# Squares of the transposed input in place of a second, token-major load of x; small tables computed on GpSimd; the first slabs and the first x tile loaded by halves

## The chip, the cores and the metric

One Trainium2 chip, 8 cores, one program on all of them with other data. Each core computes 128 of the 1024 output rows (tokens); nothing is exchanged between cores. The metric is the device time of the slowest core in microseconds (us).

## What is computed

The reference is one residual block with two mixers. Cut to what matters here:

```python
h = rms_norm(x, pre_norm_w)            # x * rsqrt(mean(x*x, over 1024 channels) + eps) * w
z = h @ w_in + b_in                    # q k v f_logit gate_a x_r gate_r mg_a mg_r
y_a = forgetting_attention(q, k, v, log_sigmoid(f_logit))
y_a = (y_a * silu(gate_a)) @ w_branch_a
xc = causal_depthwise_conv(x_r, conv_w, conv_b)
r, i = sigmoid(xc @ rg_wa + rg_ba), sigmoid(xc @ rg_wx + rg_bx)   # 16 blocks of 64
y_r = rg_lru(xc, r, i, rg_lambda)      # a = exp(-8 r softplus(-lambda)); h_t = a h_{t-1} + sqrt(1-a^2) i x
y_r = (y_r * silu(gate_r)) @ w_branch_r
m = sigmoid(mg_a) * y_a + sigmoid(mg_r) * y_r
x = x + rms_norm(m @ w_out, post_norm_w)
```

All tensors are float32, the batch is 1, the sequence 1024 tokens, the width 1024.

## The kernel before

Every core holds its own 128 tokens last in a window of 1024 tokens (tokens ahead of the sequence are padding), and computes keys, values and the recurrence for the whole window, queries and gates for its own 128 tokens.

**Products.** Float32 operands are split in two parts: `hi`, a copy in a shorter format that ScalarE writes, and `lo = x - hi`, which VectorE computes. TensorE then makes three passes (hi·hi, lo·hi, hi·lo). `tile_part(name, i, dst, k0, k1)` makes one 128-channel tile of the input projection for all 1024 tokens: for each of 8 input tiles kt, three passes by two halves of 512 columns, into a pair of PSUM banks (`ps_a`, `ps_b`). `first_values(t)` does the first 4 heads' values and the forget logits for token tile t (8 kt by three passes of 272 columns).

**Weights** come as slabs of 128x1024, in the order in which they are used, through a ring of 7 raw buffers `w_lo_f` (SyncE issues; slab n waits until slab n-7 was used) into `w_hi` (6 buffers, ScalarE's `hi_until(n)`, L413) and `w_lo` (in place, VectorE's `lo_until(n)`, L748).

**The input** is transposed on the host (`xt`: channel on the partitions). It is loaded tile by tile into `h_lo_f`; ScalarE's `h_high(kt)` (L461) writes `h_hi` times the pre-norm weight, VectorE's `h_low(kt)` (L793) overwrites the raw tile with `h_lo`. The norm's factor 1/rms is applied behind the products: rows of it (`rv`, one value per token on the free axis) multiply what leaves PSUM. For the sums of squares the same window is loaded a second time, token-major, into eight buffers that are free so early (`x_sb`), and `x_squares(t)` (L457) squares a tile on ScalarE with an accumulated row sum. From the 8 sums come `st8` (mean, root, reciprocal), a copy over 128 columns (`rstd_cols`, L1001), 8 transposes on TensorE (L1352) and `rv` (L1005).

**Order.** Each engine's program is written out by hand, with semaphores between engines; an engine works strictly in that order. At the start: SyncE issues slab 0, x tile 0, slab 1, x tiles 1 to 7, slabs 2 to 4 (the first values' weights), the 8 token-major tiles of x (L322), then slabs 5 on. The small parameters (`small`, semaphore `s_prm`) come on ScalarE's queue. TensorE does kt by kt the tile `xr` 0 and the tile `k` 0, then `first_values(0..2)`, the transposes of `rstd_cols`, `first_values(3..7)`, the gate products `gates(0, 0)`, the queries' first chunk, the transposes of the forget gates, tile `k` 1 and so on: seven more head pairs and channel tiles in one pattern, then the output products. VectorE computes, between `lo_until(4)` and the wait for the sums of squares (L997), two groups of small tables with 8 to 24 columns: softplus of the recurrence's parameter as a series (`rgk`, L961 to L978), first used in `decay_tanh(0)`, and the convolution's bias and edge corrections (`conv_c`, `tapb`, `fix`, L984 to L993), first used in `conv_first(0)` and `conv_heads(0)`.

GpSimd makes constants, issues the gate weights (L362), the keys' other halves (L366, L367) and the forget rows (L372, L382, L384).

## Time and profile before

| | before |
|---|---|
| median of 3 runs | 475.58 us (474.19 to 476.79) |
| profiled execution, its own time | 474.09 us |
| span of its slowest core (core 3), first to last instruction | 472.3 us |
| spans of the 8 cores | 467.7 to 472.3 us |
| TensorE busy | 445.9 us, 94% |
| VectorE, ScalarE, GpSimd busy | 340.8, 299.2, 31.4 us |
| moved by DMA | 62.79 MB |

The span leaves out what lies around the first and last instruction (474.09 - 472.3 = 1.8 us). Times below are microseconds from the span's start. TensorE is the engine that is nearly always busy; the other engines' idle time matters only where TensorE waits for them.

### The profile page before, as it was taken

Reading aid. Unit: us, or ns where it says so; the run is one execution under the profiler, and the core shown is the slowest. Engines: PE = TensorE matmul, PEld = TensorE weight load, DVE = VectorE, ACT = ScalarE, POOL = GpSimd, SP = SyncE. Lnnn points to the kernel's source line nnn. Section 1 sums busy time; section 2 is a strip of 40 time slices with the busy share of each in tenths; the row PEclk is TensorE's granted clock in tenths of the full one; section 3 lists DMA queues with packets and bytes.
Section 4 is the critical chain, followed back from the end, with each engine's and each line's share of the span. In section 5 each row is a group of like instructions: output and inputs, shape, how many; then the busy total and the mean of one; then the engine's idle time right before and its main releaser. Section 6 shows DMA issues by size and latency. Waiting matters only on the chain. (4 is left out here: it accounts for less than half of the span.)

```text
span 472.3 us, 5690 instructions; the slowest of 8 cores (467.7 to 472.3 us)
## 1 busy us (share of the span) xinstructions
PE 445.9 (94%) x2138; PEld 360.2 (76%) x2138; DVE 340.8 (72%) x430; ACT 299.2 (63%) x369; POOL 31.4 (7%) x64
## 2 busy tenths in 40 slices
PE   0998989999989999999999999999999999979995
PEld 0788977788868878887888888888888888855561
DVE  4873786879699577886679757978679666878722
ACT  3766387765975596747955684549664866497121
POOL 1000010211000010000100010001000100000000
...
DMA packets 18491, 62.79 MB, mean 133 GB/s; under 512 B 2752, under 2 KB 2880, under 8 KB 18464
## 3 DMA queue, kind: packets, MB, share of 16 engines
...
q8 instruction: 17, 0.28, 0.2%
q10 hardware_dynamic: 144, 0.09, 0.1%
...
## 5 line engine op out<-in xcount | busy, mean ns | idle before, releaser
L748 DVE TENSOR_TENSOR w_lo<-w_lo_f,w_hi 128x1024 fp32r<-128x1024 f32 (+2 forms) x70 | 83.2, 1206 | 24.1 <-ACT w_hi L413 23.9
L413 ACT ACTIVATE w_hi<-w_lo_f 128x1024 fp32r<-128x1024 f32 (+2 forms) x70 | 72.0, 1042 | 19.3 <-PE ps_b L1216 8.1
L1216 PE MATMUL ps_b<-h_hi,w_hi 128*128 128x512 f32 x224 | 71.7, 402 | 0.8 <-DVE w_lo L748 0.8
L1216 PE MATMUL ps_b<-h_hi,w_lo 128*128 128x512 f32 x224 | 70.1, 394 | 0.0
L1216 PE MATMUL ps_b<-h_lo,w_hi 128*128 128x512 f32 x224 | 69.4, 391 | 0.0
L1216 PE MATMUL ps_a<-h_hi,w_hi 128*128 128x512 f32 x128 | 40.7, 399 | 11.1 <-ACT h_hi L461 11.1
L1216 PEld LDWEIGHTS ps_b<-h_hi,w_lo 128*128 128x128 f32 x224 | 42.6, 190 | 9.2
L1216 PEld LDWEIGHTS ps_b<-h_lo,w_hi 128*128 128x128 f32 x224 | 42.5, 190 | 9.3
L1216 PEld LDWEIGHTS ps_b<-h_hi,w_hi 128*128 128x128 f32 x224 | 41.0, 191 | 9.1 <-issue 1.3
L1216 PE MATMUL ps_a<-h_hi,w_lo 128*128 128x512 f32 x128 | 40.0, 394 | 0.0
L1216 PE MATMUL ps_a<-h_lo,w_hi 128*128 128x512 f32 x128 | 39.9, 393 | 0.0
L1216 PEld LDWEIGHTS ps_a<-h_hi,w_hi 128*128 128x128 f32 x128 | 23.8, 191 | 15.5 <-issue 11.1
L1230 PE MATMUL ps_a<-w_hi,h_hi 128*128 128x512 f32 x80 | 31.4, 392 | 0.3 <-DVE w_lo L748 0.3
L831 DVE SCALAR_TENSOR_TENSOR xc<-xpad,small,xc 128x1024 f32<-128x1024 f32 x24 | 30.8, 1284 | 0.8
L1232 PE MATMUL ps_a<-w_hi,h_lo 128*128 128x512 f32 x80 | 31.2, 390 | 0.0
L1231 PE MATMUL ps_a<-w_lo,h_hi 128*128 128x512 f32 x80 | 31.2, 390 | 0.0
L1216 PEld LDWEIGHTS ps_a<-h_hi,w_lo 128*128 128x128 f32 x128 | 24.3, 190 | 5.2
L1216 PEld LDWEIGHTS ps_a<-h_lo,w_hi 128*128 128x128 f32 x128 | 24.3, 190 | 5.2
L865 DVE SCALAR_TENSOR_TENSOR xc_lo_f<-xc_hi_f,xc_lo_f 128x1024 f32<-128x1024 f32 x8 | 9.8, 1224 | 23.3 <-ACT xc_hi_f L530 23.3
L853 DVE SCALAR_TENSOR_TENSOR k_lo<-i_t,small,k_hi 64x1024 fp32r<-64x1024 f32 x16 | 20.5, 1279 | 7.7 <-ACT k_hi L482 7.4
L546 ACT ACTIVATE p_t<-ps_x 128x512 fp32r<-128x512 f32 x32 | 17.5, 596 | 13.1 <-PE ps_x L1297 12.7
L482 ACT ACTIVATE k_hi<-i_t,small 64x1024 fp32r<-64x1024 f32 x16 | 18.3, 1145 | 9.5 <-DVE i_t L845 9.3
...
## 6 DMA issues: line engine op xcount, KB each, us to landing
...
xc<-in_x SPq DMA_DIRECT2D x2, 512.0 KB, 16.3
...
w_lo_f<-in_slabs SPq DMA_DIRECT2D x2, 408.0 KB, 16.3
```

The lines of the kernel that those rows point to most:

```text
L413: nc.scalar.activation(w_hi[:, s % RING_HI, 0:width(m)], w_lo_f[:, m % RING_LO, 0:width(m)], ACT.Copy).then_inc(s_whi, 1)
L482: nc.scalar.activation(k_hi[rows, h, :], kk[rows, :], ACT.Identity, bias=par("k", i, rows)).then_inc(s_khi, 1)
L546: nc.scalar.activation(p_t[:, 4 * g:4 * g + 4, 0, :], four(turned_bank(g)), ACT.Copy).then_inc(s_phi, 1)
L748: nc.vector.tensor_tensor(w_lo[:, m % RING_LO, 0:width(m)], w_lo_f[:, m % RING_LO, 0:width(m)], w_hi[:, s % RING_HI, 0:width(m)].bitcast(f ...
L831: nc.vector.scalar_tensor_tensor(xc[:, :], xpad[:, j:j + SEQ], par(f"tap{j}", i), xc[:, :], ALU.mult, ALU.add).then_inc(s_conv, 1)
L853: nc.vector.scalar_tensor_tensor(k_lo[rows, h, :], kk[rows, :], par("k", i, rows), k_hi[rows, h, :].bitcast(f32), ALU.add, ALU.subtract).t ...
L865: nc.vector.scalar_tensor_tensor(s_t, a_t, 1.0, s_t, ALU.add, ALU.mult).then_inc(s_rg, 1)
L1216: last = mm(dst[:, b * BANK:(b + 1) * BANK], w[:, cols], h[:, kt, b * BANK:(b + 1) * BANK], start=(kt == 0 and p == 0), stop=(kt == KT - 1 ...
L1230: mm(dst, h_hi[:, kt, OWN], whi[:, cols], start=(kt == 0), stop=False)
L1231: mm(dst, h_hi[:, kt, OWN], wlo[:, cols], start=False, stop=False)
L1232: last = mm(dst, h_lo[:, kt, OWN], whi[:, cols], start=False, stop=(kt == KT - 1))
```

## The change

Four parts.

1. The token-major load of x is gone (8 DMAs of 512 KB; only a core's own 128 rows are still loaded at the end). `x_squared(kt)` squares the transposed tile on ScalarE into the buffers that held the token-major tiles (now `sq`); `squares_added(kt)` sums the eight squares on VectorE into `sq[0]`; 8 transposes on TensorE turn that sum into `ps_s`, and a reduction on VectorE gives the 8 sums of squares. `h_low(kt)` waits for `x_squared(kt)`, as it overwrites the raw tile.
2. The small tables are computed on GpSimd, each instruction waiting for the one before it: 16 in `conv_tables`, behind the wait for `small` and ahead of the gate weights' DMAs, and 21 in `softplus_tables`, ahead of the keys' other halves. Of the softplus, |x| and max(-x, 0) go to ScalarE, three steps stay on VectorE.
3. Slabs 0 and 1 and x tile 0 are loaded and split in halves of 512 columns. SyncE's order becomes slab 0 first half, x tile 0 first and second half, slab 1 first half, x tile 1, the slabs' second halves, x tiles 2 to 7, slabs 2 on. ScalarE, VectorE and TensorE follow; TensorE takes in each kt the two passes that need `h_hi` for both tiles, then the pass with `h_lo` for both.
4. The order around `first_values` is written anew: four tiles instead of three stand ahead of the transposes of `rstd_cols`; the eight new transposes stand in the middle of `first_values(1)`; ScalarE loads the table for the root ahead of time; VectorE's and ScalarE's steps of the first convolution, keys and slabs 5 to 8 change places, and in the second head pair slab `gr` + 1 and `xr_evacuate(1)` change places.

The new semaphore `s_sq` ("x_squared") is bound again further down to the one that the decay's root used before ("sqrt_ready"), so that one semaphore counts the eight squares and, later, the roots.

```diff
-        x_sb = [i_t[:, :], xc_lo_f[:, :], xc_hi_f[:, :], probs[:, :], p_flat[:, 0:SEQ], p_flat[:, SEQ:2 * SEQ], xc[:, :], xpad[:, PAD:]]
+        sq = [i_t[:, :], xc_lo_f[:, :], xc_hi_f[:, :], probs[:, :], p_flat[:, 0:SEQ], p_flat[:, SEQ:2 * SEQ], xc[:, :], xpad[:, PAD:]]
...
+        s_sq, s_acc, s_aturn, s_tab, s_warm = sem("x_squared"), sem("squares_added"), sem("squares_turned"), sem("tables"), sem("sqrt_set")
...
+                load_half(0, 0, s_first_in[0])
+                sy.dma_start(h_lo_f[:, 0, 0:BANK], xt[0][:, 0:BANK]).then_inc(s_xt0, 16)
+                sy.dma_start(h_lo_f[:, 0, BANK:], xt[0][:, BANK:]).then_inc(s_xt[0], 16)
+                load_half(1, 0, s_first_in[1])
+                for kt in range(1, KT):
                     sy.dma_start(h_lo_f[:, kt, :], xt[kt]).then_inc(s_xt[kt], 16)
-                    if kt == 0:
-                        load(1)
-                for n in range(2, 5):
-                    load(n)
-                for t in range(TT):
-                    sy.dma_start(x_sb[t], x[t]).then_inc(s_x[t], 16)
-                for n in range(5, RING):
+                    if kt == 1:
+                        for n in range(2):
+                            load_half(n, 1, w_in_sem[n])
+                for n in range(2, RING):
...
-                sy.dma_start(x_own, x[TT - 1]).then_inc(s_fin_in, 16)
+                sy.dma_start(x_own, x).then_inc(s_fin_in, 16)
...
+                def table(ins):
+                    tabs[0] += 1
+                    ins.then_inc(s_tab, 1)
+                    pool.wait_ge(s_tab, tabs[0])
...
+                def conv_tables():
+                    pool.wait_ge(s_prm, 16)
+                    xr_bias = prm[:, R_PRM["xr"], :]
+                    table(nc.gpsimd.tensor_tensor(sp[:, 0, :], tap(0), tap(1), ALU.add))
...
+                    for i in range(CT):
+                        table(nc.gpsimd.tensor_tensor(fix[:, i, :, :], tapb[:, i, :].unsqueeze(1).to_broadcast([P, TT, PAD]), heads, ALU.mult))
...
+                def softplus_tables():
+                    pool.wait_ge(s_sp, 3)
+                    pool.wait_ge(s_pro, 3)
+                    table(nc.gpsimd.tensor_tensor(sp[:, 3, :], sp[:, 1, :], sp[:, 1, :], ALU.mult))
+                    table(nc.gpsimd.tensor_scalar(sp[:, 4, :], sp[:, 3, :], 1.0 / 17, 1.0 / 15, ALU.mult, ALU.add))
+                    for k in (13, 11, 9, 7, 5, 3, 1):
+                        table(nc.gpsimd.tensor_tensor(sp[:, 4, :], sp[:, 4, :], sp[:, 3, :], ALU.mult))
+                        table(nc.gpsimd.tensor_scalar(sp[:, 4, :], sp[:, 4, :], 1.0 / k, None, ALU.add))
...
+                conv_tables()
                 pool.wait_ge(s_xt[KT - 1], 16)
                 gate_weights(0)
                 pool.dma_start(c_d[2], pad_mask.to_broadcast([HEADS, SEQ])).then_inc(s_padm, 16)
-                pool.wait_ge(s_ss, TT)
+                pool.wait_ge(s_acc, KT - 1)
                 nc.gpsimd.memset(f_2, 1.0).then_inc(s_fones, 1)
+                softplus_tables()
                 keys_other_half(0)
...
-                def x_squares(t):
-                    act.wait_ge(s_x[t], 16)
-                    if t:
-                        act.wait_ge(s_ss, t)
-                    nc.scalar.activation(k_hi[:, 0, :], x_sb[t], ACT.Square, accum_out=st8[:, 0, t:t + 1]).then_inc(s_ss, 1)
+                def first_hi(n, b):
+                    cols = slice(b * BANK, (b + 1) * BANK)
+                    act.wait_ge(w_in_sem[n] if b else s_first_in[n], 16)
+                    nc.scalar.activation(w_hi[:, n, cols], w_lo_f[:, n, cols], ACT.Copy).then_inc(s_whi if b else s_first_hi, 1)
+                    done[0] += b
+                def x_squared(kt):
+                    nc.scalar.activation(sq[kt], h_lo_f[:, kt, :], ACT.Square).then_inc(s_sq, 1)
                 def h_high(kt):
                     act.wait_ge(s_xt[kt], 16)
-                    nc.scalar.activation(h_hi[:, kt, :], h_lo_f[:, kt, :], ACT.Copy, scale=par("pre", kt)).then_inc(s_hhi, 1)
+                    cols = slice(0 if kt else BANK, SEQ)
+                    nc.scalar.activation(h_hi[:, kt, cols], h_lo_f[:, kt, cols], ACT.Copy, scale=par("pre", kt)).then_inc(s_hhi, 1)
...
+                def h_high_first():
+                    act.wait_ge(s_prm, 16)
+                    act.wait_ge(s_xt0, 16)
+                    nc.scalar.activation(h_hi[:, 0, 0:BANK], h_lo_f[:, 0, 0:BANK], ACT.Copy, scale=par("pre", 0)).then_inc(s_h0, 1)
...
+                    act.wait_ge(s_tab, N_TABLES)
...
-                act.wait_ge(s_prm, 16)
-                hi_until(0)
+                first_hi(0, 0)
+                h_high_first()
                 h_high(0)
-                hi_until(1)
-                for kt in range(1, KT):
+                first_hi(1, 0)
+                x_squared(0)
+                h_high(1)
+                x_squared(1)
+                first_hi(0, 1)
+                first_hi(1, 1)
+                for kt in range(2, KT):
                     h_high(kt)
+                    x_squared(kt)
                 hi_until(4)
-                act.wait_ge(s_pro, 2)
+                act.wait_ge(s_tab, 16)
+                nc.scalar.activation(sp[:, 1, :], prm[:, R_PRM["lam"], :], ACT.Abs).then_inc(s_sp, 1)
+                nc.scalar.activation(sp[:, 2, :], prm[:, R_PRM["lam"], :], ACT.Relu, scale=-1.0).then_inc(s_sp, 1)
+                act.wait_ge(s_sp, 2)
                 nc.scalar.activation(sp[:, 0, :], sp[:, 1, :], ACT.Exp, scale=-1.0).then_inc(s_sp, 1)
-                for t in range(TT):
-                    x_squares(t)
+                nc.scalar.activation(st8[:, 1, TT:TT + 1], st8[:, 0, TT:TT + 1], ACT.Sqrt).then_inc(s_warm, 1)
                 act.wait_ge(s_var, 1)
...
                 first_values_hi(2)
+                first_values_hi(3)
                 conv_first(0)
-                first_values_hi(3)
                 gate_weights_hi(0)
+                hi_until(5)
+                first_values_hi(4)
+                hi_until(6)
+                first_values_hi(5)
+                conv_hi(0)
                 keys_hi(0)
-                conv_hi(0)
-                first_values_hi(4)
-                hi_until(5)
-                first_values_hi(5)
-                hi_until(6)
                 first_values_hi(6)
                 hi_until(7)
                 first_values_hi(7)
...
+                def squares_added(kt):
+                    dve.wait_ge(s_sq, kt + 1)
+                    if kt > 1:
+                        dve.wait_ge(s_acc, kt - 1)
+                    nc.vector.tensor_tensor(sq[0], sq[0], sq[kt], ALU.add).then_inc(s_acc, 1)
                 def h_low(kt):
                     dve.wait_ge(s_hhi, kt + 1)
+                    dve.wait_ge(s_sq, kt + 1)
                     nc.vector.scalar_tensor_tensor(h_lo[:, kt, :], h_lo_f[:, kt, :], par("pre", kt), h_hi[:, kt, :].bitcast(f32),
                                                    ALU.mult, ALU.subtract).then_inc(s_hlo, 1)
...
+                first_lo(0, 0)
+                first_lo(1, 0)
+                h_low(0)
                 dve.wait_ge(s_prm, 16)
-                lo_until(0)
-                h_low(0)
-                lo_until(1)
-                for kt in range(1, KT):
+                h_low(1)
+                first_lo(0, 1)
+                first_lo(1, 1)
+                for kt in range(2, KT):
                     h_low(kt)
-                    if kt == 1:
-                        seq(nc.vector.tensor_scalar(sp[:, 2, :], prm[:, R_PRM["lam"], :], -1.0, None, ALU.mult))
-                        seq(nc.vector.tensor_tensor(sp[:, 1, :], sp[:, 2, :], prm[:, R_PRM["lam"], :], ALU.max))
+                    squares_added(kt - 1)
                 lo_until(4)
-
-                dve.wait_ge(s_sp, 1)
+                squares_added(KT - 1)
+                dve.wait_ge(s_sp, 3)
...
+                dve.wait_ge(s_aturn, 1)
+                nc.vector.tensor_reduce(st8[:, 0, 0:TT], ps_s[:, :].rearrange("p (t c) -> p t c", c=P), AX.X, ALU.add).then_inc(s_ss, 1)
+                dve.wait_ge(s_ss, 1)
...
+                first_values_lo(2)
+                first_values_lo(3)
                 dve.wait_ge(s_rturn, 1)
                 nc.vector.tensor_tensor(four(rv[:, :]), four(ps_x[:, :]), valid.unsqueeze(2).to_broadcast([P, TT, P]), ALU.mult).then_inc(s_rv, 1)
                 dve.wait_ge(s_rv, 1)
                 xr_evacuate(0)
-                first_values_lo(2)
+                keys_scaled(0)
                 conv_heads(0)
                 conv(0, 1)
-                first_values_lo(3)
                 conv(0, 2)
                 conv(0, 3)
-                keys_scaled(0)
+                first_values_lo(4)
+                first_values_lo(5)
+                gate_weights_lo(0)
                 conv_lo(0)
-                gate_weights_lo(0)
-                first_values_lo(4)
                 lo_until(5)
-                first_values_lo(5)
+                first_values_lo(6)
                 lo_until(6)
-                first_values_lo(6)
+                first_values_lo(7)
                 lo_until(7)
-                first_values_lo(7)
                 lo_until(LAST["q", 0])
-                keys_lo(0)
+                keys_lo(0, (0,))
                 forget_logs()
...
+                    if i == 0 and kt_first(k0):
+                        pe.wait_ge(s_first_lo, n + 1)
+                        whi, wlo = w_hi[:, n, :], w_lo[:, n, :]
+                    else:
+                        whi, wlo = slab(n)
...
-                    tile_part("xr", 0, ps_a, kt, kt + 1)
-                    tile_part("k", 0, ps_b, kt, kt + 1)
+                    for passes in ((0, 1), (2,)):
+                        tile_part("xr", 0, ps_a, kt, kt + 1, passes)
+                        tile_part("k", 0, ps_b, kt, kt + 1, passes)
                 pe.wait_ge(s_const, 6)
-                for t in range(3):
-                    first_values(t)
+                first_values(0)
+                first_values(1, 0, KT // 2)
+                pe.wait_ge(s_acc, KT - 1)
+                for t in range(TT):
+                    last = nc.tensor.transpose(ps_s[:, t * P:(t + 1) * P], sq[0][:, t * P:(t + 1) * P], ident[:, :])
+                last.then_inc(s_aturn, 1)
+                first_values(1, KT // 2, KT)
+                pe.wait_ge(s_ss, 1)
+                first_values(2)
+                first_values(3)
                 pe.wait_ge(s_rcols, 1)
                 pe.wait_ge(s_v0lo, 2)
                 for t in range(TT):
                     last = nc.tensor.transpose(ps_x[:, t * P:(t + 1) * P], rstd_cols[:, t, :], ident[:, :])
                 last.then_inc(s_rturn, 1)
-                for t in range(3, TT):
+                for t in range(4, TT):
```

VectorE at the start, before (`h_lo` is the transposed input's lower part, `w_lo` a slab's, `sp` a small table):

```order
L748 TENSOR_TENSOR w_lo<-w_lo_f_50,w_hi 128x1024
L793 SCALAR_TENSOR_TENSOR h_lo<-h_lo_f_49,small,h_hi 128x1024
L748 TENSOR_TENSOR w_lo<-w_lo_f_50,w_hi 128x1024
L793 SCALAR_TENSOR_TENSOR h_lo<-h_lo_f_49,small,h_hi 128x1024
L961 TENSOR_SCALAR sp<-small 128x8
L962 TENSOR_TENSOR sp<-sp,small 128x8
L793 SCALAR_TENSOR_TENSOR h_lo<-h_lo_f_49,small,h_hi 128x1024 x6
L748 TENSOR_TENSOR w_lo<-w_lo_f_50,w_hi 128x816 x2
L748 TENSOR_TENSOR w_lo<-w_lo_f_50,w_hi 128x544
```

and now, from the third `h_low` on (`i_t` holds the growing sum):

```order
L876 SCALAR_TENSOR_TENSOR h_lo<-h_lo_f_49,small,h_hi 128x1024
L871 TENSOR_TENSOR i_t<-i_t,xc_lo_f_53 128x1024
L876 SCALAR_TENSOR_TENSOR h_lo<-h_lo_f_49,small,h_hi 128x1024
L871 TENSOR_TENSOR i_t<-i_t,xc_hi_f_52 128x1024
...
L871 TENSOR_TENSOR i_t<-i_t,xc 128x1024
L816 TENSOR_TENSOR w_lo<-w_lo_f_50,w_hi 128x816 x2
L816 TENSOR_TENSOR w_lo<-w_lo_f_50,w_hi 128x544
L871 TENSOR_TENSOR i_t<-i_t,xpad 128x1024
```

Seven additions have come between the `h_low` steps; the tables' first two steps are gone from there.

GpSimd, from the end of its constants to the keys' copies, before:

```order
L351 AFFINE_SELECT mask_b<-mask_b 128x128
L362 DMA gw_raw<-in_gate_w 64x2x64 x2
L376 DMA c_scratch<-in_pad_mask 16x1024
L378 MEMSET p_t_f_51 16x1024
L366 DMA k_hi<-k_hi 64x1024
L367 DMA k_hi<-k_hi 64x1024
```

and now, as far as the first step of the second group of tables (20 more follow ahead of the copies of `k_hi`):

```order
L389 TENSOR_TENSOR tapb<-sp,small 128x8
L390 TENSOR_TENSOR tapb<-sp,small 128x8
L391 TENSOR_TENSOR tapb<-small 128x8
L392 TENSOR_TENSOR conv_c<-sp,small 128x8
L393 TENSOR_TENSOR conv_c<-conv_c,small 128x8
L395 TENSOR_TENSOR fix<-tapb,small 128x24 x8
L371 DMA gw_raw<-in_gate_w 64x2x64 x2
L424 DMA c_scratch<-in_pad_mask 16x1024
L426 MEMSET p_t_f_51 16x1024
L400 TENSOR_TENSOR sp<-sp 128x8
```

All of GpSimd's DMAs of the first 60 us now stand behind tables.

## Rows read from the trace of the kernel before

**Rows 1.** The page: busy time and span of the engines.

```profile
span 472.3 us, 5690 instructions; the slowest of 8 cores (467.7 to 472.3 us)
PE 445.9 (94%) x2138; PEld 360.2 (76%) x2138; DVE 340.8 (72%) x430; ACT 299.2 (63%) x369; POOL 31.4 (7%) x64
```

**Rows 2.** Who TensorE waited for, whole span: us in total, times, longest.

```profile
PE ps_a L1216 <- ACT h_hi L461: 11.1, 1, 11.1
PE ps_s L1285 <- DMA k_hi<-k_hi: 2.0, 1, 2.0
PE ps_s L1285 <- ACT probs L538: 1.8, 1, 1.8
PE ps_x L1352 <- DVE v_st L777: 1.6, 1, 1.6
PE ps_s L1333 <- DVE v_st L777: 1.5, 1, 1.5
```

**Rows 3.** Timeline of TensorE: start, duration, line, operation, count, idle before.

```profile
11.10 1.19 PE L1216 MATMUL ps_a<-h_hi,w_hi 128*128 128x512 f32 x2 [11.10 <-ACT h_hi L461]
...
16.32 0.62 PE L1216 MATMUL ps_a<-h_hi,w_hi 128*128 128x512 f32 x2
...
35.39 0.28 PE L1252 MATMUL ps_x<-w_hi,h_hi 128*128 128x272 f32 x1
...
44.30 0.29 PE L1254 MATMUL ps_s<-w_hi,h_lo 128*128 128x272 f32 x1
...
46.14 1.06 PE L1352 MATMUL ps_x<-ident,probs 128*128 128x128 f32 x8 [1.56 <-DVE v_st L777]
46.97 0.37 PE L1252 MATMUL ps_s<-w_hi,h_hi 128*128 128x272 f32 x1
...
62.34 0.29 PE L1254 MATMUL ps_x<-w_hi,h_lo 128*128 128x272 f32 x1
64.12 0.47 PE L1333 MATMUL ps_s<-xc_hi,gw_hi 128*128 128x512 f32 x1 [1.49 <-DVE v_st L777]
72.86 0.70 PE L1216 MATMUL ps_b<-h_hi,w_hi 128*128 128x512 f32 x2 [0.50 <-DVE w_lo L748]
```

**Rows 4.** Timeline of ScalarE, same columns.

```profile
7.54 1.06 ACT L413 ACTIVATE w_hi<-w_lo_f 128x1024 fp32r<-128x1024 f32 x1 [4.86 <-DMA small<-in_small]
9.81 1.15 ACT L461 ACTIVATE h_hi<-h_lo_f,small 128x1024 fp32r<-128x1024 f32 x1 [1.22 <-DMA h_lo_f<-in_xt]
11.35 1.06 ACT L413 ACTIVATE w_hi<-w_lo_f 128x1024 fp32r<-128x1024 f32 x1 [0.40 <-DMA w_lo_f<-in_slabs]
13.06 1.15 ACT L461 ACTIVATE h_hi<-h_lo_f,small 128x1024 fp32r<-128x1024 f32 x1 [0.65 <-DMA h_lo_f<-in_xt]
14.84 2.38 ACT L461 ACTIVATE h_hi<-h_lo_f,small 128x1024 fp32r<-128x1024 f32 x2 [0.63 <-DMA h_lo_f<-in_xt]
...
41.29 1.06 ACT L457 ACTIVATE k_hi<-xpad 128x1024 fp32r<-128x1024 f32 x1 [0.47 <-DMA xpad<-in_x]
```

**Rows 5.** Timeline of VectorE, same columns.

```profile
16.09 2.48 DVE L793 SCALAR_TENSOR_TENSOR h_lo<-h_lo_f,small,h_hi 128x1024 fp32r<-128x1024 f32 x2 [0.28 <-ACT h_hi L461]
...
42.55 0.93 DVE L997 TENSOR_SCALAR st<-st 128x8 f32<-128x8 f32 x1 [5.37 <-ACT k_hi L457]
...
96.02 2.35 DVE L748 TENSOR_TENSOR w_lo<-w_lo_f,w_hi 128x1024 fp32r<-128x1024 f32 x2
```

**Rows 6.** Timeline of GpSimd, same columns.

```profile
1.47 0.29 POOL L349 TENSOR_SCALAR_AFFINE_SELECT ident<-ident 128x128 f32<-128x128 f32 x1 [0.24 <-POOL mask_b L346]
...
42.50 0.94 POOL L378 MEMSET p_t_f<- 16x1024 f32 x1 [18.03 <-ACT k_hi L457]
```

**Rows 7.** Stretches: us, busy time of each engine, granted clock, DMA share, GB/s.

```profile
35.00:45.00 10.00, 9.59 (x75) 9.29 (x73) 3.73 (x16) 7.95 (x14) 0.94 (x1) 1.00 0.93 317
139.00:141.00 2.00, 2.00 (x11) 2.00 (x11) 2.00 (x2) 0.60 (x1) 1.05 (x2) 0.51 0.03 6
141.00:145.00 4.00, 4.00 (x15) 3.19 (x15) 3.96 (x6) 3.78 (x5) 0.00 (x0) 0.82 0.02 4
```

89 lines of the change are left out of this document (48 added, 41 removed).

## The prediction

> **What bounds the kernel now.** I read the page first: TensorE is busy for 445.9 of 472.3 us [rows 1]. So 26.4 us at most can come from its gaps, and a change of order elsewhere is worth only what it takes out of a gap or of TensorE's own work. The waits of TensorE say where the gaps are [rows 2]: 11.1 us before its first product, then five smaller ones, two of them (1.6 and 1.5 us) in the part that is rewritten. Then I read the timelines of the first 75 us, engine by engine [rows 3 to 6]. From 16.3 us TensorE runs one kt, 12 matmuls of 512 columns, in (35.39 - 16.32)/7 = 2.72 us without a gap. The first kt took 16.32 - 11.10 = 5.22 us, since its matmuls were issued 0.43 us apart instead of 0.23.
>
> **Start.** What has to arrive decides the first product. Before, 600 KB (slab 0, `small`) were in by 7.54, 1112 KB (with x tile 0) by 9.81, 1624 KB (slab 1) by 11.35, 2136 KB (x tile 1) by 13.06 [rows 4]. I read the new order on this curve: half of slab 0, `small` and half of x tile 0 are 600 KB, so 7.5; the second half of x tile 0 is there at 856 KB, about 8.7; slab 1's first half at 1112 KB, 9.8; x tile 1 at 1624 KB, 11.35. `h_high` on half a tile I put at 0.65 us (an estimate from 1.15 for a whole one [rows 4]), so TensorE begins at about 7.5 + 0.65 + 0.1 = 8.3 instead of 11.1. It can't run through: tile `k` needs slab 1's half split (9.8 + 0.65 on ScalarE + 0.65 on VectorE = 11.2). Four matmuls of `xr` fill 8.3 to about 10.3; the other eight of kt 0 run from 11.2 at 0.23 to 0.43 us apart: kt 0 ends at 13.1 to 14.6; I take 14.0. Seven kt at 2.72 end at 33.0 instead of 35.39: **-2.3 us**. Bounds: nothing arrives earlier (2 KB rows instead of 4 KB, `small` still at 7.54): only the split halves gain, about -0.5; kt 0 ends at 13.1: -3.2.
>
> **Does the rest of the phase keep up?** ScalarE now has per kt one `h_high` (2.38/2 = 1.19) and one square (1.06) [rows 4]: 2.25 us. VectorE has one `h_low` (2.48/2 = 1.24) and one addition, which I price as the two-input subtraction of the same size (2.35/2 = 1.18): 2.42 us [rows 5]. Both are under TensorE's 2.72, and x tile 2 comes behind the same 2648 KB as before (14.84). Work of VectorE from 11.2 to the last addition: 8 x 1.24 + 7 x 1.18 + 2 halves at 0.65 + the three slabs of the first values (2176 columns, 2.5 by their size) = 22.0 us, so 33.2 us; with its waits for squares some 35. TensorE needs the sum only at 33.0 + 4.5 = 37.5 (one and a half tiles of `first_values` at (44.43 - 35.39)/3 = 3.01). So the eight squares and seven additions cost nothing on the path, with some 2.5 to 4 us of cover on VectorE; without that cover each would cost its own 1.2 us.
>
> **The norm's factor.** TensorE gets 8 transposes more: 46.97 - 46.14 = **+0.83 us** [rows 3]. The reduction (1.2 us, estimate by the same 1024 columns) hides behind the second half of `first_values(1)` (1.5 us). Removed are both gaps around it. At 46.14 the transposes waited for the factor, which waited for the last token-major tile at 41.29 [rows 4, 5]: from 44.43 to 46.14, **-1.7 us**; now the factor is ready at about 43, while TensorE reaches these transposes at 33.0 + 12.0 + 0.8 = 45.9 or later. At 64.12 the gates waited from 62.47 for VectorE's chain of convolution and values: **-1.65 us**. New chain: `rv` can start at 46.8, then three PSUM reads (1.2 each), three taps (1.25 each), four small steps and the two splits end at about 57.5; TensorE arrives at 33.0 + 8 x 3.01 + 2 x 0.83 = 58.7. The wait of 0.5 us at 72.86 is for a slab behind the same steps; I count -0.4 us. Where a stall goes, the next thing due is slab 5 to 8's lower parts; VectorE has them 1 us ahead each. They are loaded sooner, as the second x no longer fills the queues (share 0.93 of the DMA engines from 35 to 45 us [rows 7]).
>
> **The tables.** 37 small steps leave VectorE, where they lay in idle time (it waited 5.37 us behind them [rows 5]): worth nothing there. On GpSimd no such step is in the trace. Its nearest rows [rows 6]: a pass over 128x128 took 0.29 us, behind a wait of 0.24 us for its own semaphore (together 0.53); a memset of 1024 columns took 0.94. I take 0.53 us a step, as the waits are part of the change: the 16 of `conv_tables` run from 7.5 to 16, needed when ScalarE comes to its exponential, at 14.8 + 6 x 2.25 + 2.5 = 31; the 21 of `softplus_tables` run from 37 to 48, needed by the key copies behind them (near 58, when ScalarE has split the first keys) and by `decay_tanh(0)`, which stands behind the second gate product, so near 68 or later. The lower bound, 0.29, only leaves more room. The upper one, 0.94 + 0.24 = 1.18 us, gives 26 and 62 us: the first in time, the second 4 us late for the key copies, whose users, the first scores, stand another 25 us down. So 0.
>
> **Everything else** costs nothing I can find: ScalarE's earlier table load fills idle time, the exchange of one slab and `xr_evacuate(1)` moves one 1.2 us step by one place, the renamed semaphore only weakens a wait that the exponential behind the root, on the same engine, covers. Behind 75 us TensorE waits little (its largest gaps are 2.0 and 1.8 us [rows 2]), so what it gains ahead it keeps.
>
> **Sum:** -2.3 + 0.83 - 1.7 - 1.65 - 0.4 = -5.2 us. The profiled execution took 474.09, so it would be 468.9; it lies 1.5 us under the median of the runs, 475.58, so the median becomes **470.4 us** (-1.1%). A measurement of this kernel can tell about 0.5% (2.4 us) from no change.
>
> **Rivals.**
>
> *The start doesn't come earlier* (A). For it: bytes alone may not set landings. Against: the five landings of [rows 4] grow evenly with the bytes. Then -0.5 in place of -2.3: 472.2 us.
>
> *The gain is given back further down* (B). TensorE reaches the first scores 5 us sooner, and these need rows that go through memory, a root, an exponential and a slab ring; the gaps of 2.0 and 1.8 us [rows 2] speak for it, as there such chains were last. Against: every link of that chain starts from a TensorE result, so it moves along. With 3 us given back: 473.4 us, no change.
>
> *GpSimd and VectorE hold each other up* (C, slower). If a table step occupies something that a two-input step of VectorE also needs, each of the 16 steps between 8 and 30 us adds its length h to VectorE's chain, which is then the bound. The place is `h_low` and the squares' sum; it decides from where 16h exceeds the cover of about 4 us (h = 0.25), eats the gain at 16h = 9.2 (h = 0.58) and gives, at h = 1, 16 - 4 - 5.2 = +6.8: 482.4 us. For it: the trace has no GpSimd read beside VectorE's work at all. Against: the pass of 0.29 us over 16 times the columns [rows 6], which makes h under 0.3. The Trainium skill, SBUF — State Buffer, "Who interferes with whom", has this as a rule: a VectorE instruction with two SBUF inputs and a GpSimd instruction that reads SBUF exclude each other for a whole instruction. By that rule the mechanism exists, and only h is open. A page of the skill also prices a start: GPSIMD Engine Reference, "Instruction dispatch", says that the first call of freshly loaded code on this engine costs about 6 us; by that the first tables would end at 22 instead of 16 us, still ahead of 30.
>
> *The clock* (D). Behind TensorE's gap near 137 us the granted clock was 0.51 for 2 us and 0.82 for 4 [rows 7], worth 1.7 us. Whether that falls out or comes twice after a shift is open: 1.7 us either way within the forecast.
>
> **Numbers.** Forecast 0.65 (467.6 to 473), A 0.12, B 0.12, C 0.11. Faster by over 0.5% means under 473.2: the forecast, A and a part of B, 0.80; within 0.5% 0.11; slower 0.09, C with h over 0.7. The range runs from 467.6 (all terms at their good end and the clock) to 474.6, which takes in A and B.
>
> **What would show it.** Right: TensorE's first matmul near 8.3 us and its first `first_values` near 33; no wait before the transposes of `rstd_cols` nor before the gates; gates' first matmul near 58.7; GpSimd's last table before 55. Wrong: TensorE waiting for `h_lo` in the first phase (VectorE too slow), for the sum of squares, or for the reduction (`conv_tables` late, which stand ahead of it through ScalarE's exponential); GpSimd's steps over 0.8 us; a first matmul at 10 us.

## The result and the profile after

| | before | after |
|---|---|---|
| median | 474.66 us (10 runs) | 468.63 us (467.87 to 470.01, 9 runs) |
| ratio | | 0.9873, 95% interval 0.9857 to 0.9889 |
| profiled execution, own time | 474.09 us | 469.64 us |
| span of its slowest core | 472.3 us (core 3) | 467.8 us (core 5) |
| spans of the 8 cores | 467.7 to 472.3 us | 462.0 to 467.8 us |

The kernel is 1.3% faster: 6.0 us by the medians, 5.2 forecast, 468.6 against 470.4 us. On the shared chip a whole die is slower in some runs (480 us and more); ratios leave these out, and two kernels below have no ratio, as too few other runs were left. The page after (TensorE was busy 445.9 us, [rows 1]):

```profile
span 467.8 us, 5754 instructions; the slowest of 8 cores (462.0 to 467.8 us)
PE 444.5 (95%) x2146; PEld 359.2 (77%) x2146; DVE 342.4 (73%) x401; ACT 297.7 (64%) x367; POOL 40.5 (9%) x101
```

Whom TensorE waited for, core 5 (us in total, times, longest):

```profile
PE ps_a L1288 <- ACT h_hi L520: 11.0, 1, 11.0
PE ps_s L1357 <- DMA k_hi<-k_hi: 2.0, 1, 2.0
PE ps_s L1357 <- ACT probs L599: 1.8, 1, 1.8
...
PE ps_b L1288 <- DVE w_lo L816: 0.2, 1, 0.2
```

Against [rows 2], the two waits of 1.6 and 1.5 us for `v_st` are gone. The first wait is as long as it was: 11.0 us. TensorE's timeline, same core:

```profile
11.04 1.31 PE L1288 MATMUL ps_a<-h_hi,w_hi 128*128 128x512 f32 x2 [11.04 <-ACT h_hi L520]
...
16.27 0.62 PE L1288 MATMUL ps_a<-h_hi,w_hi 128*128 128x512 f32 x2
...
35.34 0.28 PE L1324 MATMUL ps_x<-w_hi,h_hi 128*128 128x272 f32 x1
...
39.86 1.04 PE L1424 MATMUL ps_s<-ident,i_t 128*128 128x128 f32 x8
40.65 0.37 PE L1324 MATMUL ps_x<-w_hi,h_hi 128*128 128x272 f32 x1
...
48.41 1.04 PE L1433 MATMUL ps_x<-ident,probs 128*128 128x128 f32 x8
...
61.33 0.39 PE L1405 MATMUL ps_s<-xc_hi,gw_hi 128*128 128x512 f32 x1
...
69.47 0.70 PE L1288 MATMUL ps_b<-h_hi,w_hi 128*128 128x512 f32 x2 [0.24 <-DVE w_lo L816]
```

Read it against [rows 3]. The first values begin at 35.34 as they did at 35.39: on the slowest core of each execution the start has brought nothing. From there to the gates it is 25.99 us instead of 28.73. The new transposes take 0.79 us (39.86 to 40.65); no bracket of idle time stands at them, at 48.41 or at 61.33; the 0.50 us at 72.86 has become 0.24.

ScalarE's first steps, core 5:

```profile
7.09 0.63 ACT L506 ACTIVATE w_hi<-w_lo_f 128x512 fp32r<-128x512 f32 x1 [4.43 <-DMA w_lo_f<-in_slabs]
10.17 0.72 ACT L520 ACTIVATE h_hi<-h_lo_f,small 128x512 fp32r<-128x512 f32 x1 [2.45 <-DMA h_lo_f<-in_xt]
```

and on its neighbour, core 4:

```profile
4.72 0.63 ACT L506 ACTIVATE w_hi<-w_lo_f 128x512 fp32r<-128x512 f32 x1 [2.06 <-DMA w_lo_f<-in_slabs]
6.96 0.72 ACT L520 ACTIVATE h_hi<-h_lo_f,small 128x512 fp32r<-128x512 f32 x1 [1.61 <-DMA h_lo_f<-in_xt]
```

The same bytes land 2.4 to 3.2 us apart on two neighbours. Over the 8 cores, TensorE's first product stood at 9.3, 10.7, 8.7, 11.1, 10.3, 9.6, 10.0, 9.8 us before, and at 10.1, 7.7, 8.5, 10.1, 7.8, 11.0, 9.7, 8.1 after. After, one core of each pair (0, 1), (2, 3), (4, 5), (6, 7) is early and the other 1.6 to 3.2 us later; before, three pairs lay 0.8 to 2.4 us apart and the pair (6, 7) only 0.2. The early ones went from 9.35 to 8.0 us on average, the late ones from 10.5 to 10.2. Which core of a pair is late changes from execution to execution; that one is late did not, in either profiled execution of the changed kernel.

VectorE after (sum of squares, reduction of the turned sum, `rstd_cols`, `rv`), core 5:

```profile
35.16 1.22 DVE L871 TENSOR_TENSOR i_t<-i_t,xpad 128x1024 f32<-128x1024 f32 x1
...
41.01 1.22 DVE L1056 TENSOR_REDUCE st<-ps_s 128x8 f32<-128x1024 f32 x1 [4.10 <-PE ps_s L1424]
...
42.95 0.69 DVE L1062 COPY probs<-st 128x1024 f32<-128x1024 f32 x1
...
49.66 1.22 DVE L1068 TENSOR_TENSOR rv<-ps_x,small 128x1024 f32<-128x1024 f32 x1
```

GpSimd after, core 5:

```profile
8.06 0.44 POOL L386 TENSOR_TENSOR sp<-small 128x8 f32<-128x8 f32 x1 [5.82 <-DMA small<-in_small]
8.58 0.20 POOL L387 TENSOR_TENSOR sp<-sp,small 128x8 f32<-128x8 f32 x1
8.86 0.20 POOL L388 TENSOR_TENSOR sp<-sp,small 128x8 f32<-128x8 f32 x1
...
10.55 2.72 POOL L395 TENSOR_TENSOR fix<-tapb,small 128x24 f32<-128x24 f32 x8
...
43.06 0.68 POOL L408 TENSOR_SCALAR rgk<-sp 128x8 f32<-128x8 f32 x1
43.82 0.23 POOL L409 TENSOR_SCALAR rgk<-sp 128x8 f32<-128x8 f32 x1
```

The sum of squares is ready at 36.4, and TensorE turns it at 39.86: 3.5 us to spare. A table step takes 0.20 us, 0.28 us with its wait; the groups end at 13.3 and 44.1 us.

**Where the time went.** Means over the 8 cores of one profiled execution each, for before and after and for the runs below, so that they can be read together. The columns after the first product are distances: to the first matmul of the first values, from there to the gates' first, to the first turned query chunk, to the first turned row sums of the attention (between 104 and 116 us). The column "mean span" is from all runs that the ratios use: the span averaged over the 8 cores, less the same for the kernel before in the same batch; its standard error is 0.2 to 0.5 us.

| kernel | first product | to first values | to gates | to query chunk | to row sums | ratio to before | mean span |
|---|---|---|---|---|---|---|---|
| before | 9.95 | 24.26 | 28.59 | 11.58 | 38.36 | 1 | 0 |
| after | 9.12 | 24.50 | 25.99 | 10.98 | 37.36 | 0.9873 (0.9857 to 0.9889) | none |
| changed_again | 8.74 | 25.13 | 25.98 | 10.98 | 37.24 | 0.9875 (0.9844 to 0.9907) | -5.5 |
| order_alone | 9.49 | 24.46 | 24.98 | 10.98 | 37.26 | 0.9912 (0.9880 to 0.9945) | -5.4 |
| first_order_back_again | 8.85 | 24.59 | 28.02 | 11.58 | 37.43 | 0.9948 (0.9926 to 0.9969) | -3.0 |
| second_order_back | 8.60 | 24.72 | 25.99 | 10.97 | 38.19 | 0.9907 (0.9881 to 0.9932) | -4.1 |
| squares_undone | 8.36 | 24.40 | 25.21 | 10.93 | 37.08 | 0.9852 (0.9823 to 0.9881) | -6.5 |
| squares_undone_again | 8.70 | 24.69 | 25.22 | 10.93 | 37.49 | 0.9897 (0.9857 to 0.9936) | -6.0 |
| squares_and_tables_undone | 8.66 | 24.20 | 25.35 | 10.87 | 37.41 | 0.9856 (0.9825 to 0.9886) | -6.6 |
| tables_on_vector | 8.76 | 24.21 | 31.83 | 10.97 | 37.17 | 1.0019 (0.9977 to 1.0061) | +0.7 |
| whole_loads | 9.54 | 26.20 | 25.99 | 10.98 | 37.12 | 0.9923 (0.9893 to 0.9953) | -3.3 |
| gated_start | 8.12 | 26.31 | 25.99 | 10.97 | 37.15 | 0.9916 (0.9877 to 0.9955) | -3.6 |
| gpsimd_dose | 8.74 | 31.14 | 26.23 | 10.98 | 37.18 | none | none |

From before to after: first product -0.83, the way to the first values +0.24, to the gates -2.60, to the query chunk -0.60, to the row sums -1.00, together -4.8 us by 108 us. The last marks of the same kind, near 434 us, lie 5.3 us earlier. The other 0.7 of the 6.0 is not placed; the metric is the slowest core's, the marks are means, and the mean span of changed_again fell by 5.5. The changed kernel was run beside its variants in the last batch only; for the others the segments and the mean span carry more than the ratio, whose intervals mostly overlap.

### The profile page after: what moved, and what is told of

It reads as the page before. It is cut to its first block and busy times, and to the rows that moved or that the text cites. A ratio compares the mean times of both kernels' runs of the same rounds, so it can differ in the third digit from the quotient of the medians.

```text
span 467.8 us, 5754 instructions; the slowest of 8 cores (462.0 to 467.8 us)
## 1 busy us (share of the span) xinstructions
PE 444.5 (95%) x2146; PEld 359.2 (77%) x2146; DVE 342.4 (73%) x401; ACT 297.7 (64%) x367; POOL 40.5 (9%) x101
## 5 line engine op out<-in xcount | busy, mean ns | idle before, releaser
L816 DVE TENSOR_TENSOR w_lo<-w_lo_f,w_hi 128x1024 fp32r<-128x1024 f32 (+2 forms) x68 | 80.6, 1204 | 19.1 <-ACT w_hi L462 19.1
L462 ACT ACTIVATE w_hi<-w_lo_f 128x1024 fp32r<-128x1024 f32 (+2 forms) x68 | 69.7, 1042 | 14.2 <-PE ps_b L1288 8.1
L599 ACT ACTIVATE probs<-ps_s,ngm 128x1024 f32<-128x1024 f32 x16 | 17.9, 1116 | 8.7 <-DVE ngm L972 8.7
## 6 DMA issues: line engine op xcount, KB each, us to landing
h_lo_f<-in_slabs SPq DMA_DIRECT2D x4, 1024.0 KB, 10.3
```

The source lines that it names most:

```text
L462: nc.scalar.activation(w_hi[:, s % RING_HI, 0:width(m)], w_lo_f[:, m % RING_LO, 0:width(m)], ACT.Copy).then_inc(s_whi, 1)
L599: nc.scalar.activation(probs[:, :], ps_s[:, :], ACT.Exp, bias=ngm[:, u:u + 1], accum_out=rs[:, u:u + 1]).then_inc(s_exp, 1)
L816: nc.vector.tensor_tensor(w_lo[:, m % RING_LO, 0:width(m)], w_lo_f[:, m % RING_LO, 0:width(m)], w_hi[:, s % RING_HI, 0:width(m)].bitcast(f ...
```

## The experiments

Each kernel is the changed one with the edit shown, but for order_alone, which starts from the kernel before.

**The new order alone.** Part 4 of the change on the kernel before: whole loads, token-major squares, tables on VectorE.

```diff
-                for t in range(3):
+                for t in range(4):
                     first_values(t)
                 pe.wait_ge(s_rcols, 1)
```

(and the new sequences of ScalarE and VectorE as in the change, with `keys_lo` in halves and the second head pair's exchange)

> The kernel before with the new order alone (four tiles of first values ahead of the transposes of the factor, the new order of convolution, keys and slabs, slab gr + 1 behind xr_evacuate(1)); x is still loaded twice, nothing is halved, the tables are on VectorE. Theory O (the gain is the order's): the gap of 1.7 us ahead of the transposes of the factor and the 1.65 us ahead of the gates go, without the 0.83 us of eight more transposes, and about 1 us in the second head pair: 4.4 us faster than before, ratio 0.991; TensorE waits neither before the transposes nor before the gates. Theory S (the squares are needed, since the factor comes too late from the token-major tiles): the gap at the transposes shrinks, but the chain behind it stays last at the gates: 1 to 2 us faster, ratio 0.996 to 0.998.

Measured: 469.24 us, ratio 0.9912. To the gates it takes 24.98 us instead of 28.59, to the query chunk 0.60 less, to the row sums 1.10 less. That is 5.3 us behind the first values, more than the whole change has there (4.2). No gap stands at the transposes or the gates, though the token-major tiles are still loaded and squared; core 0:

```profile
44.46 1.04 PE L1353 MATMUL ps_x<-ident,probs 128*128 128x128 f32 x8
...
57.39 0.39 PE L1334 MATMUL ps_s<-xc_hi,gw_hi 128*128 128x512 f32 x1
```

So the order takes the gaps, and the squares are not needed for that. By the mean span the order alone brings 5.4 us, as much as the whole change with 5.5. Its ratio is less good because its slowest core lies 4.0 us above the mean of the eight, 2.3 in changed_again; whether the halves or something else keeps the cores closer together there, no run shows.

**The first order back.** ScalarE, VectorE and TensorE between the sums of squares and the second key tile as before; the second pair's exchange stays.

```diff
-                first_values(2)
-                first_values(3)
+                first_values(2)
                 pe.wait_ge(s_rcols, 1)
```

> The changed kernel with the order around the first values as before: three tiles ahead of the transposes of the factor, the old order of keys, convolution and slabs 5 to 8 on VectorE and ScalarE. Theory W (the gap ahead of the gates was the order's): the factor is ready well before the transposes, so no gap there, but the gates wait 1.5 us again: 1.5 to 2 us slower than the changed kernel, ratio to before 0.991. Rival (the gap ahead of the gates came from the late factor, which the squares cured): no difference, 0.987.

Measured: no ratio came of it (median 482.27 us); on cores 0 to 3, 6 and 7 the waits of 1.5 and 0.5 us were back. It was run once more.

> The changed kernel with the order of before on ScalarE, VectorE and TensorE between the sums of squares and the second key tile. Theory (the waits there are worth what they last): a wait of about 1.5 us before the gates for first_values_lo and one of about 0.5 us at 70 us are back, none before the transposes, so 1.8 to 2.4 us above the changed kernel of this batch. Rival (a later slack takes it up): within 0.7 us of the changed kernel.

Measured: 471.9 us, ratio 0.9948, against 0.9875 for the changed kernel in the same batch: 3.3 us apart by the medians, 2.5 by the mean span, and the intervals of the ratios do not overlap. TensorE's waits, slowest core (6):

```profile
PE ps_s L1404 <- DVE v_st L845: 1.5, 1, 1.5
...
PE ps_b L1287 <- DVE w_lo L816: 0.5, 1, 0.5
```

Segments: +2.04 to the gates, +0.60 to the query chunk, 2.6 us, and the first of them the same on every core; a little above the 1.8 to 2.4 that the waits alone gave. No wait at the transposes of `rstd_cols`. So of the middle's gaps, the one at the gates is due to the order; the one at the transposes is closed by either the order (order_alone) or the squares (this run).

**The second pair's exchange back.**

The change has a step on ScalarE there too: its `hi_until(FIRST["gr", 0] + 3)` has become `hi_until(FIRST["v", 2])`, one slab further, ahead of the exponentials. Both are taken back (VectorE's lines first, then ScalarE's).

```diff
-                lo_until(FIRST["gr", 0] + 1)
-                xr_evacuate(1)
                 lo_until(FIRST["gr", 0] + 2)
+                xr_evacuate(1)
...
-                hi_until(FIRST["v", 2])
+                hi_until(FIRST["gr", 0] + 3)
                 exp_row(0)
...
                 exp_row(1)
+                hi_until(FIRST["v", 2])
```

> The changed kernel with the order of the second head pair as before (slab gr + 1 and gr + 2 ahead of xr_evacuate(1) on VectorE, slab gr + 4 behind the second exponential on ScalarE). Theory Q: the wait of about 0.5 us for a slab's lower part at the third values' first kt comes back, with the issue wait at the first scores on some cores: 0.5 to 1 us slower than the changed kernel, ratio to before 0.989. Rival: that gap went only because all came earlier; then no difference, 0.987.

Measured: 469.21 us, ratio 0.9907. The way to the row sums is 38.19 instead of 37.36 us, or 37.24 in changed_again. TensorE in it, core 5:

```profile
99.52 1.03 PE L1369 MATMUL ps_x<-ident,probs 128*128 128x128 f32 x8
101.13 0.71 PE L1288 MATMUL ps_b<-h_hi,w_hi 128*128 128x512 f32 x2 [0.58 <-DVE w_lo L817]
```

and in the changed kernel, core 5:

```profile
102.50 1.04 PE L1369 MATMUL ps_x<-ident,probs 128*128 128x128 f32 x8
103.29 0.70 PE L1288 MATMUL ps_b<-h_hi,w_hi 128*128 128x512 f32 x2
```

From the one start to the next it is 1.61 us in the first and 0.79 in the second; the bracket tells 0.58 of it. The step that VectorE was late with, in the variant:

```profile
99.76 1.22 DVE L817 TENSOR_TENSOR w_lo<-w_lo_f,w_hi 128x1024 fp32r<-128x1024 f32 x1 [1.38 <-ACT w_hi L462]
```

It waited 1.38 us for ScalarE's upper part, which ScalarE writes at 98.68 there, behind the second exponential, and in the changed kernel in a row with three others at 85.74:

```profile
85.74 3.90 ACT L462 ACTIVATE w_hi<-w_lo_f 128x1024 fp32r<-128x1024 f32 x4
```

So the row puts the gain on ScalarE's one slab; the two exchanges were not tried one without the other, so their shares are read and not measured.

**The squares undone.** Token-major load and ScalarE's `accum_out` squares back, no additions, no eight transposes; tables stay on GpSimd, halves and order stay.

```diff
-                    squares_added(kt - 1)
...
+                for t in range(TT):
+                    x_squares(t)
...
-                first_values(1, 0, KT // 2)
-                pe.wait_ge(s_acc, KT - 1)
-                for t in range(TT):
-                    last = nc.tensor.transpose(ps_s[:, t * P:(t + 1) * P], sq[0][:, t * P:(t + 1) * P], ident[:, :])
-                last.then_inc(s_aturn, 1)
-                first_values(1, KT // 2, KT)
-                pe.wait_ge(s_ss, 1)
+                first_values(1)
```

> The changed kernel without the squares of the transposed x: the eight token-major tiles are loaded and squared on ScalarE as before, no additions on VectorE, no eight transposes; halves, tables on GpSimd and order stay. Theory O: the same as the changed kernel or 0.8 us faster (no transposes): ratio to before 0.986. Theory S: the factor is 2 to 3 us later, TensorE waits ahead of the transposes or the gates: 1 to 3 us slower than the changed kernel, ratio 0.990 to 0.993.

> The changed kernel with the token-major load and ScalarE's summed squares back, and neither additions nor the eight transposes. Theory (the squares cost what their eight transposes take on TensorE, 0.8 to 1.0 us, and free nothing that TensorE waits for once the order is new): 0.8 to 1.6 us under the changed kernel of this batch, ratio 0.983 to 0.987. Rival (the load of 4.2 MB more costs something that shows in some runs only): equal to the changed kernel or above it.

Measured: 467.09 us, ratio 0.9852, and the second time 468.43 us, 0.9897, beside 468.58 us, 0.9875 for the changed kernel. The segment to the gates is 25.2 us both times, 0.8 under the changed kernel's 26.0; on most cores it is 25.0. On two of sixteen cores TensorE waits 1.3 to 1.4 us for the factor instead (core 4 of the first run):

```profile
46.79 1.07 PE L1423 MATMUL ps_x<-ident,probs 128*128 128x128 f32 x8 [1.36 <-DVE v_st L852]
```

The slowest core's time doesn't settle it: one of the two runs lies below the changed kernel, the other on it. The mean span does: 463.9 us against 464.5 in the one batch that holds both (standard error of the difference 0.2), and 6.5 and 6.0 us under before instead of 5.5. So the squares cost 0.6 us or a little more, which fits the eight transposes on TensorE, and bring nothing that these runs show.

**The tables back on VectorE, with the squares.**

```diff
-                conv_tables()
...
+                softplus_tables()
+                conv_tables()
                 dve.wait_ge(s_aturn, 1)
```

> The changed kernel with all 37 table steps back on VectorE, behind the last addition and ahead of the reduction of the squares. The prediction costed moving them at nothing. Theory V (they would now be on the path): VectorE is free at 36.9 us in the changed kernel and the reduction starts at 41.0; 37 steps at 0.20 us are 7.6 us, so the reduction is 3.5 us late, TensorE waits that long ahead of first_values(2) and does not get it back: 3.4 us slower than the changed kernel, ratio to before 0.994. Rival (the prediction's: idle time hides them): no difference, 0.987.

Measured: the whole gain is gone, ratio 1.0019. VectorE, core 1:

```profile
37.00 0.17 DVE L1008 TENSOR_TENSOR sp<-sp 128x8 f32<-128x8 f32 x1
...
43.01 1.71 DVE L1005 TENSOR_TENSOR fix<-tapb,small 128x24 f32<-128x24 f32 x8
44.75 1.22 DVE L1052 TENSOR_REDUCE st<-ps_s 128x8 f32<-128x1024 f32 x1
```

37 steps at 0.21 us run from 37.0 to 44.7; the transposes that the reduction reads are done at 40.4, it starts at 44.75, and TensorE, whose third tile of first values waits for it, waits:

```profile
PE ps_s L1320 <- DVE st L1052: 4.1, 1, 4.1
```

Every core has this wait, 2.6 to 4.2 us, 3.9 on average; the segment to the gates is 31.83 instead of 25.99. The rest is the clock, core 1 (us, busy time of TensorE, weight load, VectorE, ScalarE, GpSimd, granted clock, DMA share, GB/s):

```profile
47.00:50.00 3.00, 3.00 (x15) 3.00 (x14) 1.46 (x5) 0.60 (x2) 0.00 (x0) 0.50 0.00 0
50.00:55.00 5.00, 5.00 (x36) 5.00 (x35) 0.63 (x2) 0.51 (x2) 0.00 (x0) 0.81 0.01 3
```

The gap ends at 46.03. TensorE was granted 0.50 (the lower of its levels, 1.2 GHz) from then to 50 us, as it already was at the gap's end, and 0.81 over the next 5: 2.0 + 0.95 us more of the same work by the clock, 2.7 by the segment (32.87 less 25.99 and the gap of 4.15). Core 3, whose wait was 2.6 us, kept 1.00 from 42 to 57 us, and its segment grew by 2.7, the wait alone.

**Both undone.**

> As squares_undone_again, and the 37 small tables on VectorE again, where it waits for the last token-major square. Theory (the tables are worth something only beside the squares: they lie in VectorE's wait of about 5 us): within 0.7 us of squares_undone_again, no wait of TensorE for the factor before about 46 us over 0.5 us, against 2.6 to 4.2 us with the squares. Rival (the tables cost VectorE 4 us on the path whatever the squares do): 2.5 to 4 us above squares_undone_again, with a wait of TensorE at the transposes of the factor's columns.

Measured: 467.58 us, ratio 0.9856, the segment to the gates 25.35 against 25.22. The 37 steps lie where they lay before, ahead of VectorE's wait for the last token-major square (4.63 us on core 5). TensorE waits 0.5 to 0.8 us for the factor on three cores. The tables' move is worth nothing without the squares, and 5.8 us beside them: two parts of one trade.

**Whole loads.** Slabs 0, 1 and x tile 0 whole as before; TensorE's new order of passes stays.

```diff
-                load_half(0, 0, s_first_in[0])
-                sy.dma_start(h_lo_f[:, 0, 0:BANK], xt[0][:, 0:BANK]).then_inc(s_xt0, 16)
-                sy.dma_start(h_lo_f[:, 0, BANK:], xt[0][:, BANK:]).then_inc(s_xt[0], 16)
-                load_half(1, 0, s_first_in[1])
+                load(0)
+                sy.dma_start(h_lo_f[:, 0, :], xt[0]).then_inc(s_xt[0], 16)
+                load(1)
...
```

(and the splits on ScalarE and VectorE whole; both lower parts of the slabs now stand ahead of `h_low(0)`)

> The changed kernel with slabs 0 and 1 and x tile 0 loaded and split whole; all else stays. By the traces of all cores the halves are worth 0.6 us at the first value product on average, and nothing on the later core of each pair: theory P (a pair of cores shares what decides the start) 0.3 to 0.8 us slower than the changed kernel, ratio to before 0.988 to 0.989. Theory B of the prediction (landing goes by a core's own bytes) would have it 2.3 us slower than the changed kernel, ratio 0.992.

Measured: 471.4 us, ratio 0.9923. The first product is at 9.54 us, 0.4 later than with halves; but the way to the first values is 26.20 instead of 24.50. TensorE, core 4:

```profile
10.71 1.05 PE L1276 MATMUL ps_a<-h_hi,w_lo 128*128 128x512 f32 x2
14.49 1.22 PE L1276 MATMUL ps_b<-h_hi,w_hi 128*128 128x512 f32 x2 [2.73 <-DVE w_lo L810]
```

Such a wait, 0.3 to 2.7 us, stands on every core, 1.0 on average, for slab 1's lower part. It is a little over half of the 1.7 us; the rest is that the matmuls go on 0.43 us apart for longer, on core 4 up to 19.8 us. In order_alone, with whole loads and the old passes, the first values come at 33.95, here at 35.73, in the changed kernel at 33.61 and 33.87. So the new passes need the halves. As a pair they bring about 0.6 us: the five kernels of the table that start like the changed one reach the first values at 32.97 to 33.87, mean 33.44, before and order_alone at 34.20 and 33.95. Halves with the old passes were not run.

**A gated start.** SyncE issues the x tiles from 1 on only when x tile 0's first half has landed.

```diff
+                sy.wait_ge(s_xt0, 16)
                 for kt in range(1, KT):
```

> The changed kernel with one wait more on SyncE: x tile 1 and all behind it are issued only when the first half of x tile 0 has landed (about 7 to 10 us). Theory P (in each pair of cores one is served first, and the later one's first halves wait behind the other's later loads): with the queues that short, the later core's first product comes at 8 us instead of 10, the first core's stays at 7.5 to 8; but x tile 1 and 2 come 2 to 4 us later, so the time is 1 us faster to 3 us slower. Rival R (the later core is late for a reason of its own): its first product stays at 10 us and all behind it is 3 us later: 3 us slower or more.

Measured: first products at 7.1 to 8.8 us, mean 8.12: the late cores gain 1.6 us (8.6 instead of 10.2). The way to the first values grows to 26.31, as x tile 2 now comes late (TensorE waits 0.2 to 1.9 us for it on the six cores that have the wait); 468.94 us, ratio 0.9916. Core 1:

```profile
19.26 0.69 PE L1289 MATMUL ps_a<-h_hi,w_hi 128*128 128x512 f32 x2 [1.86 <-ACT h_hi L516]
```

So most of the late core's delay comes from what is issued behind its first bytes, and gating only shifts the debt. All eight cores were gated at once, so the run doesn't tell a core's own later loads from its neighbour's.

**A dose for GpSimd.** Twelve multiplications of 128x512 that nobody reads, behind `conv_tables`; this is work added to the kernel.

```diff
                 conv_tables()
+                for _ in range(12):
+                    nc.gpsimd.tensor_tensor(four(stage[:, :]), ident[:, :].unsqueeze(1).to_broadcast([P, 4, P]), ident[:, :].unsqueeze(1).to_broadcast([P, 4, P]), ALU.mult).then_inc(s_dose, 1)
...
```

(each waits for the one before it)

> The changed kernel with 12 more GpSimd steps behind the first group of tables: products of 128x512 elements, both inputs in SBUF, into a buffer that is free then; the result is not used. Theory X (a GpSimd step and a two-input VectorE step exclude each other): each step of some 1.2 us stands in VectorE's way for its length, its first phase grows by 12 x 1.2 = 14 us less 2 to 4 us of slack: 10 us slower than the changed kernel, and the h_low steps take 2 us or more beside them. Rival N (both run side by side): no difference, h_low stays at 1.28 us.

VectorE, core 0:

```profile
13.41 1.28 DVE L881 SCALAR_TENSOR_TENSOR h_lo<-h_lo_f,small,h_hi 128x1024 fp32r<-128x1024 f32 x1 [0.73 <-ACT xc_lo_f L515]
...
19.86 2.06 DVE L881 SCALAR_TENSOR_TENSOR h_lo<-h_lo_f,small,h_hi 128x1024 fp32r<-128x1024 f32 x1
21.84 2.06 DVE L876 TENSOR_TENSOR i_t<-i_t,xc_hi_f 128x1024 f32<-128x1024 f32 x1
```

GpSimd, same core, and TensorE's wait:

```profile
15.50 23.16 POOL L424 TENSOR_TENSOR stage<-ident 128x512 f32<-128x512 f32 x12
```

```profile
PE ps_a L1293 <- DVE h_lo L881: 4.6, 5, 1.0
```

Each VectorE step takes 2.06 us instead of 1.28 or 1.22 while the dose runs, and GpSimd's take 1.93 each, one to one step of VectorE. Eleven VectorE steps lengthened by about 0.8 us are 8.9 us; TensorE loses 6.6 by the first values (31.14 against 24.50). There is no ratio; the lowest time is 475.25 us, 7.4 above the changed kernel's lowest.

**The changed kernel again,** in the batch of the last variants.

> The changed kernel itself, so that it stands beside its variants on one chip. Theory: a ratio of 0.985 to 0.990 to the kernel before, first matmul 8.0 to 8.6 us on one core of each pair (0,1), (2,3), (4,5), (6,7) and 9.7 to 11.0 on the other. Rival: the split of the pairs is chance; then the late core of a pair should change places with its neighbour or all eight begin within 1 us of each other.

Measured: 468.58 us, 0.9875; first products 9.4, 7.7, 9.4, 8.0, 7.8, 9.7, 7.7, 10.1: one early and one late core in each pair, the late one at other places than above in two pairs. The early ones are a little earlier (7.8), two late ones at 9.4 lie just under what was expected.

## Why the prediction was right, and where not

**Start (-2.3 us): the mis-sized term.** It measured -0.6 at the first values (33.61 against 34.20 over the cores), -0.3 in changed_again, and about -0.6 over all kernels that start so. The step that failed is the reading of "the new order on this curve". The curve of bytes against time came from core 3, a late core. Half of slab 0 landed at 7.1 to 7.6 us on the late cores, where slab 0 and `small` had landed together at 7.54: less than half the bytes, hardly any earlier. Then x tile 0's half came at 8.8 to 10.2 instead of 7.5. A landing is not set by the bytes issued ahead of it alone: gated_start shows that those issued behind it count too. The split of each pair suggests the same of the neighbour's, which no run separates. Rival A ("bytes alone may not set landings"), with -0.5, has the right size and reason. That kt 0 takes 5 to 6 us at 0.43 us a matmul whenever it begins was right (11.04 to 16.27).

**The rest of the phase** kept up. TensorE waited for `h_lo` 0.3 us at most, on one core after and two of changed_again, and for the sum of squares never. It waited for slab 1's lower part, as the prediction had it (11.2 against 10.3), but only on one core (0.6 us), and on three in changed_again (0.3 to 0.7). The sum was there at 36.4 on a core that was 2.3 us later than forecast; the cover was 3.5 us, 2.5 to 4 forecast.

**The norm's factor and the gates (+0.83 -1.7 -1.65):** -2.5 forecast, -2.60 measured over the cores. The transposes took 0.79 us, the reduction 1.22, as put. first_order_back_again puts 2.0 us on the order up to the gates. The -0.4 at 72.86 measured -0.60.

**Tables (0).** In the changed kernel nothing waits for them, and a step took 0.28 us with its wait, where 0.53 was taken. The first step took 0.20 us on seven cores and 0.44 on core 5; a start of 6 us doesn't show. But "worth nothing there" held for the kernel before only. With the squares VectorE's idle time of 5.37 us [rows 5] turns into work and a wait of 4.1, the tables take 7.7, and left in place they cost 5.8 us up to the gates, gap and clock. The step didn't ask what the idle time would be after the other parts of the same change.

**"Everything else costs nothing": one missed gain.** The second pair's new order was read as one VectorE step moved by one place, and ScalarE's slab ahead of the exponentials was passed over; together they are worth 0.8 to 1.0 us on every core. [rows 2] was read for its largest waits only; this one was 0.34 us by its bracket on core 3 (107.71), and the time between two starts hid more.

**Rivals.** B (given back further down) didn't happen: the row sums come 4.8 us earlier at 108 us, and 5.3 near 434. The waits of 2.0 and 1.8 us for the scores are as long as before; they moved along.

C (GpSimd and VectorE hold each other up) exists as a mechanism, with a small h. In the changed kernel a table step of 0.20 us became 0.44 beside a two-input step of VectorE (8.06), and a VectorE step of 0.69 us became 0.77 at 12.10. The `h_low` of core 5 say little, as its tables end at 13.3, when the first of them has just begun. On cores 0, 3, 4 and 6 the eight `fix` steps do run beside the first `h_low` and a slab half's subtraction: they take 3.8 to 3.9 us instead of the 2.4 on cores 1 and 7, while `h_low` stays at 1.28 to 1.34 and the subtraction at 0.69. So in the changed kernel GpSimd paid for the turns, and VectorE at most 0.1 us a step. With longer steps, in the dose, VectorE pays 0.8. The Trainium skill, SBUF — State Buffer, "Who interferes with whom", has it as a rule that the two exclude each other when VectorE's instruction has two inputs in SBUF and GpSimd's reads SBUF; the rows agree. By the rows, what matters is the length of the GpSimd step: 16 steps of 0.2 us would be at most 3.2 us, inside the cover, and what was paid is far less.

D (the clock): the stretch between the first two row sums lasts 46.1 us with a lower clock behind the gap near 137 us and 44.5 without. Before 6 of 8 cores had it, after 5 of 8, in order_alone 1 of 8; changed_again, the same kernel, had it on 3, so it differs from execution to execution. Cores 0 and 1 of the profile after (46.1 and 44.5 us), both behind a wait of 1.8 us:

```profile
135.00:140.00 5.00, 5.00 (x21) 4.04 (x21) 5.00 (x6) 3.19 (x5) 1.07 (x2) 0.66 0.12 43
135.00:140.00 5.00, 5.00 (x28) 4.28 (x27) 4.89 (x7) 3.10 (x4) 0.00 (x0) 1.00 0.02 8
```

It is worth 1.6 us a core and between before and after 0.2 on average. What decides it stays open.

**The sum.** Start 1.7 us too good, second pair and query chunk 1.2 us too little, the middle right within 0.1: two errors of opposite sign. That they nearly cancel is luck; that the middle comes out is not. The median's 6.0 us has 0.7 us that no segment shows. The forecast time was 1.8 us high, 0.9 of it because the first three runs of before lay at 475.58 and all ten at 474.66.
